# Moving the branch-gate projection of a hybrid trunk into the SSD scan

## The diff under test

A `gate_unit(i)` is recorded between `stage1(i)` and `stage2(i-1)` in each of the 80 rounds per layer that have a `stage1`. It uses the z projection's two PSUM buffers, and parts of the convolution buffers `Ucp2` for weights and result. Tanh of half the input replaces Sigmoid; 0.5 t + 0.5 is applied by two DVE operations when the merge stage loads a window. The separate gate stage is gone; `ph0_gen` for layer 1 remains in its place.

```diff
+                            def gate_unit(i):
+                                u = g * NT + i
+                                gi, w = u // 5, u % 5
+                                gb_ = gi % 2
+                                wg = Ucp2[gb_][:, 1536:2048].bitcast(BF16).rearrange("p (k c) -> p k c", c=128)
+                                gst = Ucp2[gb_][:, 2048:2304].bitcast(BF16)
+                                if w == 0:
+                                    col0 = (GA0 if gi < 8 else GB0) + (gi % 8) * 128
+                                    kb.dma(wg, wview(w_in[l], col0, 128), [], [("Ucp", gb_)], q="pool")
+                                pb = (i + 1) % 2
+                                for k in range(8):
+                                    kb.mm(pp[pb][:], wg[:, k, :], hT[:, k, w * 512:(w + 1) * 512], k == 0, k == 7,
+                                          [("Ucp", gb_)] + hTw(w), [("pp", pb)])
+                                kb.act(gst, pp[pb][:], AF.Tanh, [("pp", pb)], [("Ucp", gb_)], scale=0.5)
+                                kb.dma(gT_d[gi, :, w * 512:(w + 1) * 512], gst, [("Ucp", gb_)], [("gT_d", gi)])
+
                             for i in range(NT + 2):
                                 if i < NT:
                                     stage1(i)
+                                    gate_unit(i)
                                 if 1 <= i <= NT:
                                     stage2(i - 1)
...
                 chk(3, l)
                 with contextlib.ExitStack() as st:
-                    wblk = [sbt(st, f"wgb{i}", [128, 8, 128], BF16) for i in range(2)]
-                    gS = [sbt(st, f"gS{i}", [128, TOK], BF16) for i in range(2)]
-                    pp = [pst(st, f"ppg{i}", [128, 512], F32) for i in range(4)]
-                    pi = 0
                     g0 = ph0_gen(st, 1) if l == 0 else None
-                    for gi in range(16):
-                        b = gi % 2
-                        col0 = (GA0 if gi < 8 else GB0) + (gi % 8) * 128
-                        kb.dma(wblk[b][:], wview(w_in[l], col0, 128), [], [("wgb", b)], q="pool")
-                        for w in range(NW):
-                            pb = pi % 4
-                            pi += 1
-                            for k in range(8):
-                                kb.mm(pp[pb][:], wblk[b][:, k, :], hT[:, k, w * 512:(w + 1) * 512], k == 0, k == 7,
-                                      [("wgb", b)] + hTw(w), [("ppg", pb)])
-                            kb.act(gS[b][:, w * 512:(w + 1) * 512], pp[pb][:], AF.Sigmoid, [("ppg", pb)], [("gS", b)])
-                        kb.dma(gT_d[gi], gS[b][:], [("gS", b)], [("gT_d", gi)])
-                        if g0 is not None:
-                            next(g0, None)
                     if g0 is not None:
                         for _ in g0:
                             pass
...
                         kb.dma(gbw[:], gT_d[8:16, :, ws].rearrange("b p t -> p b t"), [("gT_d", gi) for gi in range(8, 16)], ["gbw"])
+                        kb.ts(gaw[:], gaw[:], 0.5, 0.5, ALU.mult, ALU.add, ["gaw"], ["gaw"])
+                        kb.ts(gbw[:], gbw[:], 0.5, 0.5, ALU.mult, ALU.add, ["gbw"], ["gbw"])
 
                     def rstd_part(w):
                         for ti in range(4):
```

## What the kernel has to compute

```python
q, k, v, z, xbc, dt_raw, ga, gb = _split(h @ lp['w_in'], SPLIT_SIZES)
...
mix = jax.nn.sigmoid(ga) * (na @ lp['w_na_out']) + jax.nn.sigmoid(gb) * (ssd @ lp['w_ssd_out'])
x = x + mod[2] * (mix @ lp['w_o'])
```

## Baseline

| | |
|---|---|
| time, median of 2 runs | 9128.88 us (9053.08 to 9204.69) |
| the profiled execution: time / span of the slowest core | 9168.6 / 9167.0 us |
| busy: PE, DVE, ACT, POOL | 64%, 47%, 39%, 19% of the span |
| chain that ended last, by engine | PE 40%, DVE 19%, ACT 17%, issue 11%, DMA 6% |
| ACT table loads | 329, 1,283 ns each |
| `wblk_s<-w_in`, 256 KB: issue to landing | median 5.0 us (x48) |
| `wada_s<-w_ada` for layer 0, at the kernel's start: first and last of 12 loads issued | 3.83 and 84.29 us |
| `wssd_s` times `gn_s` on DVE, 128x1024 bf16 | 9.39 us for 16 |

### One profiled run, no edit

How to read it: one execution, slowest core, us unless ns; L and a number is a source line. 1 busy time by engine, 2 the same in 40 slices (tenths; PEclk the granted TensorE clock), 3 DMA queues, 4 the chain that set the end, 5 groups by cost and what they waited for, 6 DMA issues and landing times.

```text
span 9167.0 us, 96219 instructions; the slowest of 8 cores (9114.5 to 9167.0 us)
## 1 busy us (share of the span) xinstructions
PE 5893.5 (64%) x28316; PEld 2725.3 (30%) x28832; DVE 4346.6 (47%) x5471; ACT 3600.3 (39%) x6166; POOL 1726.1 (19%) x1428
## 2 busy tenths in 40 slices
PE   2466665556565757587816676656565658577979
PEld 1222224323232323233312222323232323232434
DVE  2333333766666414388232333356666662234862
ACT  1355553545454411143025555435454453012430
POOL 0000000635344301110000000025344352001000
PEclk6677876777686878799956767666676677677878
DMA  5211001010110573322431100001010103533232
GB/s 112 44 24 25 16 18 15 12 19 18 18 16 17 84 145 103 106 26 24 117 88 24 25 17 20 12 15 19 17 20 13 19 15 63 121 124 77 26 49 90
DMA packets 524601, 415.45 MB, mean 45 GB/s; under 512 B 323296, under 2 KB 469344, under 8 KB 523840
## 3 DMA queue, kind: packets, MB, share of 16 engines
q0 software_dynamic: 274560, 119.03, 11.1%
q1 hardware_dynamic: 249536, 290.22, 10.3%
HBM read 406.47 MB, written 121.73 MB: 58 GB/s over the span
## 4 chain that ended last, share of the span: by engine, by line
PE 40%; DVE 19%; ACT 17%; issue 11%; DMA 6%; another core or an unknown queue 4%; POOL 2%; SPq 1%; DVEq 0%; ACTq 0%; POOLq 0%
PE pp_p L220 9%; PE pX_p L220 6%; PE pq_p L220 6%; ACT L233 3%; PE pS_p L220 3%; DVE cgate_s L245 3%; PE pZ_p L220 2%; PE pB_p L220 2%; ACT E_s L233 2%; ACT LTt_s L233 2%; DVE t_s L236 2%; PE pseg_p L220 2%; PE pOe_p L220 2%; DVE cvt_s L245 2%
## 5 line engine op out<-in xcount | busy, mean ns | idle before, releaser
L220 PE MATMUL ppf_p<-h2T_s,wvg_s 128*128 128x512 bf16 x3450 | 859.7, 413 | 106.8 <-ACT UcpF_s L233 60.7
L236 POOL TENSOR_TENSOR DAm_s<-tri_b_s,da_b_s 128x512 bf16<-128x512 bf16 x640 | 759.4, 1210 | 71.1 <-PE pseg_p L220 69.8
L233 ACT ACTIVATE E_s<-pS_p 128x512 bf16<-128x512 f32 (+2 forms) x1280 | 650.6, 554 | 125.0 <-PE pS_p L220 89.8
L220 PE MATMUL pS_p<-qn_s,kn_s 64*128 64x512 bf16 (+2 forms) x1024 | 362.2, 435 | 514.3 <-ACT E_s L233 496.5
L220 PE MATMUL pseg_p<-tri_b_s,DAm_s 128*128 128x128 bf16 x2560 | 281.5, 251 | 603.6 <-ACT LTt_s L233 533.2
L236 DVE TENSOR_TENSOR E_s<-E_s,TB_s 128x512 bf16<-128x512 bf16 (+3 forms) x1152 | 386.4, 351 | 348.9 <-ACT E_s L233 306.2
L220 PEld LDWEIGHTS ppf_p<-h2T_s,wvg_s 128*128 128x128 bf16 x3520 | 364.8, 104 | 601.2 <-issue 410.4
L236 POOL TENSOR_TENSOR xdt_s<-xs_tok_s,dt_t_s 128x512 bf16<-128x512 bf16 x320 | 398.9, 1267 | 647.4 <-PE pY_p L220 647.4
L220 PE MATMUL pp_p<-hT_s,wblk_s 128*128 128x512 bf16 x1872 | 502.0, 435 | 9.3 <-issue 5.8
L220 PE MATMUL pX_p<-wdn_s,actT_s 128*128 128x512 bf16 x1724 | 422.7, 410 | 126.2 <-DMA wdn_s<-w_down 123.3
L233 ACT ACTIVATE UcpF_s<-ppf_p 128x256 f32<-128x256 f32 (+1 forms) x528 | 277.7, 526 | 475.8 <-DVE cval_s L245 255.6
(11 more groups left out here) (189 smaller groups left out, 10950.1 us busy)
## 6 DMA issues: line engine op xcount, KB each, us to landing
wada_s<-w_ada POOLq DMA_DIRECT2D x24, 1024.0 KB, 12.6
wvg_s<-w_up POOLq DMA_DIRECT2D x88, 256.0 KB, 4.4
xt_s<-xin SPq DMA_DIRECT2D x40, 512.0 KB
yzT_d<-yzTs_s SPq DMA_DIRECT2D x160, 128.0 KB
gT_d<-gS_s SPq DMA_DIRECT2D x32, 640.0 KB
yzw_s<-yzT_d SPq DMA_DIRECT2D x10, 2048.0 KB
x1d<-x_s SPq DMA_DIRECT2D x40, 512.0 KB
xt_s<-x1d SPq DMA_DIRECT2D x40, 512.0 KB
```

The source lines that it names most:

```text
L220: self.P.add("pe", lambda e: e.matmul(out, lhsT=lhsT, rhs=rhs, start=start, stop=stop), R, W)
L233: self.P.add("act", lambda e: e.activation(out=out, in_=in_, func=func, **kw), R, W)
L236: self.P.add(eng, lambda e: e.tensor_tensor(out=out, in0=in0, in1=in1, op=op), R, W)
```

## Timing with the edit

The kernel now needs 3.5% more time.

The changed kernel takes 9433.48 us in the median (9401.32 to 9572.91, 11 runs) against 9148.28 us for the kernel before (9053.08 to 9289.67, 10 runs), 285 us more; the ratio, which leaves out the runs slowed by one die at a lower clock, is 1.035, 95% interval 1.030 to 1.040. The profiled execution took 9550.81 us. The granted clock of TensorE was not the same on the two dies in it, so all that follows is read from one core of the die with the higher clock: core 4 of the kernel before (9114.5 us, clock 0.746) and core 4 of the changed one.

What follows compares the result with a forecast made beforehand. The prediction took a ring of engines, not one engine, to bound the scan's forward loop. Added costs of 495 us less 260 saved made it about 230 us slower: 9350 us, range 9180 to 9480.

Steps and rivals of the forecast that it cites:

- The gate stage goes, the modulation stays: 260 us off.: Gate stage: layer 1 saves 180 us, layer 0 177 less roughly 95 for modulation steps now alone; about 260 us.
- The matmuls lengthen a round by 2.0 us, 320 us in all.: Scan's forward loop: eight matmuls behind TensorE's wait take 3.0 us less about 0.9; 2.0 us in 160 rounds, 320 us.
- Tanh falls into idle time.: Scan rounds: ScalarE's added Tanh falls into idle time; no cost was put on it.
- The weights arrive 3 us late in 32 rounds, 95 us.: Every fifth scan round: weights land in 5.0 us against some 2 us of lead; 3 us in 32 rounds, 95 us.
- The merge stage loses 80 us to the order on VectorE.: Merge stage: 0.5 t + 0.5 ahead of the diagonals delays pA until gates land; 10 us in 8 windows, 80 us.
- the way to "not slower": Scan rounds: clock kept up, larger pZ slack, 1.0 us growth, weights in time; 9110 us; within 2% 0.37, faster 0.05.

## Afterwards

### Why the prediction was right

The main cause, shown: the eight gate matmuls of a round stand in TensorE's order behind its wait for ScalarE's exponentials, on the ring of engines (TensorE waits for ScalarE, VectorE for TensorE, and so round) that sets the length of a round, so an ordinary round grew from 11.3 to 13.7 us. With the weights loaded earlier and the same matmuls placed inside the wait, a round took 11.4 us; with the matmuls in their old place and seven of the eight left out it took 11.8. On the trace the move alone took 300 us out of the scan, the earlier weights 103. Placement, not the amount of work, made the change slower: the kernel with the moved matmuls and early weights took 9110 us, ratio 0.997 (0.992 to 1.002) to the kernel before, against 1.035 for the change. So it is no longer slower; that it is faster isn't shown.

The forecast was 9350 us, 9180 to 9480; the time was 9433. Step by step, on core 4 of both kernels:

- *The gate stage goes, the modulation stays: 260 us off.* Measured 244. The split by layer was less good: layer 1's stretch from the end of the scan to the merge went from 237.1 to 100.5 us, 137 less where the forecast had 180, and layer 0's from 296.0 to 188.5, 108 less where it had 82, so that the two errors cancel in part. The modulation alone needed about 91 us (the stretch of 104.1 us that holds it, less the 13.3 that layer 1 spends there without it) where the forecast had 95. On core 0, from which the 177 and 180 us of the gate stages had been read, layer 1's stretch shrank by 161 us and layer 0's by 75.
- *The matmuls lengthen a round by 2.0 us, 320 us in all.* The mechanism was right and the size a little small: 2.4 us in an ordinary round, 363 us in all with the weights early, of which 34 belong to the last point of this list. The forecast let the matmuls take 3.0 us and 0.9 of that cost nothing (which makes 2.1, written as 2.0). They put the pZ products, which VectorE needs next, off by 3.25 us, and 0.85 of that cost nothing: VectorE was busy with earlier work, and pZ itself ran faster behind them (0.38 us a product instead of 0.63). Eight matmuls took 3.55 us because most run at the lower of TensorE's two levels: median 631 ns each, at a granted clock of 0.51 (about 1.2 GHz), against 379 ns at 1.00 (2.4 GHz) with the matmuls moved into the wait, where the same eight took 1.89 us right behind other work. Behind the wait of 3.34 us, through which the clock stood at 1.00, it fell. So up to 1.7 us of a round's 2.4, an estimate from 3.55 less 1.89, is the lower clock and not the work; no run separates the two. The Trainium skill, TensorE: Matmul & The Clock Gate, section "What's actually happening", says that the array's clock is set by how busy it has lately been; the trace agrees, with 0.51 behind the wait and 1.00 inside it.
- *Tanh falls into idle time.* Right: with the matmuls in the wait the round was 11.4 us with every Tanh in it, and the table loads went from 329 to 327. The Trainium skill, ScalarE: Activation LUTs, section "Table sets: the hidden batching unit", lists tanh in the set of exp, and the two loads fewer agree.
- *The weights arrive 3 us late in 32 rounds, 95 us.* Measured 91.5 us of TensorE idle for them. With each block loaded two rounds earlier the wait was gone, and the loops with the stretches between them were 103 us shorter.
- *The merge stage loses 80 us to the order on VectorE.* Measured 73, by the mechanism named: the small diagonal matrices that open a window wait, in VectorE's order, behind two operations that wait for the gates, so the products that need no gate can't begin. With the same operations moved behind the diagonals, the layer that ran at like clocks (0.84 to 0.86) took 462.7 us, against 499.5 with the change and 463.9 before it: the whole loss came back. Their own time was put too high, 2.3 us for what took 1.23.
- *Not foreseen:* in the round of each loop that loads a stored state (its fifth chunk) that load stands behind the gate's store in SyncE's order, and the store waits for Tanh. In one of these rounds the load went out 0.48 us after the store, and TensorE then stood 4.43 us for it; eight such waits sum to 34.1 us, where the kernel before had none. With the matmuls moved into the wait they were still there, 38.7 us. No run took this wait away by itself, so its cause is read from the order and the times alone.

The sum by these measurements, 466 us more in the rounds, 73 in the merge, 244 less in the gate stage, is 295 us; with 22 us in all the rest it is the 317 us between the two cores. The medians differ by 285, the forecast's own terms give 235. That a round might grow by only 1.0 us and the weights arrive in time, the way to "not slower", did not occur: what cost nothing was about the size assumed, the matmuls ran at the lower clock level, and the weights were late in all 32 blocks. No run has all the repairs together: the moved matmuls, the early weights and the later 0.5 t + 0.5 operations.

### What to carry to other kernels

Where several engines go round in a ring, an engine's idle time can be used only by work that stands in its order *before* the wait ends; the same work behind the wait lengthened every round here, though TensorE stood idle for 3.3 us of it. Read from the timeline what stands just ahead of the longest wait, put the work there, and issue its loads a round or more ahead (two rounds were enough here). And in an in-order engine don't put an operation that waits for the last load ahead of one that others need at once.

### What the runs showed of the hardware

The same eight matmuls of 512 columns took 3.55 us after 3.34 us of waiting (with 0.94 us of small products between) and 1.89 us inside the wait, at a granted clock of 0.51 and of 1.00, that is at about 1.2 and 2.4 GHz: moving work into idle time also made the work itself cheaper. A VectorE operation with two constants on 128x4096 bf16 took 1.23 us, half of what four 128x1024 ones that multiply by a value per partition had suggested (9.39 us for sixteen). In one execution of the kernel before, the merge stage of a layer took 459 to 468 us on the cores where its granted clock was 0.84 to 0.86, and 483 to 498 us where it was 0.72 to 0.74; the scan's eight loops, bound by the ring, took 1753 to 1765 us on every core, at clocks of 0.75 to 0.78.
